# Two more blocks of the down projection as seven products, each set split over three ring groups

## The chip, the cores and the metric

The kernel runs on one core of a Trainium2 chip. The metric is the device time of one execution in microseconds, as the median of several runs; before the change it is 2212.57 us (2211.82 to 2212.94, three runs).

## The reference

Two layers of a decoder trunk over 256 tokens (two tiles of 128) of 2048 features in float32. A layer is a token mixer between `w_in` and `w_out`, a layer norm, a gated feed-forward network with a causal convolution, and a second layer norm. The change touches the last product of the network:

```python
h = silu(conv(x @ w_gate)) * (x @ w_up)      # 256 x 5632
x = layer_norm(ALPHA * x + h @ w_down, ln2_g, ln2_b)   # w_down: 5632 x 2048
```

Float32 products are made of two parts: an operand is split into a high part (rounded by ScalarE) and a low part (the rest, by VectorE), and TensorE (PE) sums high x high, high x low and low x high. So every product is three matmuls.

## The kernel before

**Ring groups.** The weights stream through a ring of six slots, `raw` (RING = 6). A group is 256 rows (two k tiles) by 512 columns, 512 KB. SP loads group n when PE has done group n - 6 (`load`, L438), ScalarE (ACT) makes the high part `whi` (`split_hi`, L651), VectorE (DVE) the low part `wlo` in place (`split_lo`, L922), and PE multiplies both token tiles by it (`rows_times_chunk`, L1394 to L1396): 2 tiles x 2 k tiles x 3 = 12 matmuls of 128x512.

**The down projection.** Output columns are four chunks c of 512, in two halves (chunks 0 and 1, chunks 2 and 3). The 44 k tiles are 22 pairs. A half needs every pair on both chunks: as groups that is two groups, 24 matmuls. Some pairs are done instead as a *set*: the 2x2 block product (two token tiles, two k tiles, two chunks) with seven products in place of eight (Strassen-Winograd), 7 x 3 = 21 matmuls (`set_of_products`, L1558 to L1560). Five pairs in the first half and four in the second are sets. `SETS_AT` holds the group numbers behind which PE does them; 70 groups are left in a layer.

**What a set needs.** Its weights come by two loads of 512 KB into `sraw` (L480): kk = 1 brings B21 and B22, kk = 0 brings B11 and B12. SP issues them behind the ring load six groups after the previous set's number; each waits for the previous set's products that read its slots (`LAST_READ`: two and four products). DVE forms the sums T1, T3, T2, T4 (`set_sum`), ACT seven high parts (`set_high`, L735), DVE seven low parts (`set_low`, L1066). Slots are reused, so `set_sum` waits for all seven products of the previous set (`set_used`). The other factors, S1 to S4, are sums of blocks of h: `form_sums`, `form_high`, `form_low`. They are formed in the first half and kept in `forms` for the second.

**Order.** Each engine runs its own loop `for n in range(DOWN)`. DVE's step n is `split_lo` of group n and then `set_steps(n)`; ACT's is `split_hi` and then its own `set_steps`. With a set at number a, DVE does `form_sums` at step a - 1, `set_sum(0)` and `form_low` at a, `set_sum(1)` and the low parts at a + 1; PE does the set behind group a. These two engines run ahead of PE as far as the ring and these waits allow.

**End of a half.** With `last` the last set's number, DVE at step last + 3 does `y_chunk` of the even chunk (L984), which waits for all products of the half, then `add_products` at last + 4 to last + 6 (L1000, L1003): eleven sums of 128x512 that add the product banks 4 to 7 into `xres`, the statistics of the even chunk (L1014), and `free_products`. `y_chunk` of chunk 1 comes three steps behind the chunk's end (L981, L990). The last five groups of a layer are done one token tile at a time (`skewed_end`). In the last layer ACT copies six pieces of the norm's gain and bias into banks freed by these sums, one a step from step 62 (`gain_or_bias`, L708).

## Time and profile before

| | us |
|---|---|
| median of three runs | 2212.57 |
| the profiled execution | 2212.4 |
| its span | 2210.4 |
| PE busy (99% of the span) | 2196.4 |
| DVE busy (69%) | 1527.7 |
| ACT busy (49%) | 1074.7 |
| granted share of TensorE's clock | 0.999 |

Busy time is the union of an engine's instructions within the span; matmuls are pipelined, so PE's own rate is read from the distance between their starts. The chain that ended last is 98% PE. The down projection runs at about 868 to 1102 us in the first layer and 1968 to 2198 us in the second.

### The profile page before, as it was taken

How to read it: one execution, taken by the hardware profiler on the slowest of the kernel's cores; microseconds unless marked ns; L12 is line 12 of the kernel's file. 1: busy time of each engine (PE TensorE's matmuls, PEld its weight loads, DVE VectorE, ACT ScalarE, POOL GpSimd, SP SyncE). 2: the span in 40 equal slices, each digit the busy share in tenths (PEclk: the TensorE clock that was granted, in tenths of full speed). 3: DMA queues.
4: the chain of work that ended last, by engine and by line, in shares of the span. 5: the costliest groups of instructions: out<-in, count | busy, mean ns of one | idle time of the engine just before them, and what ended most of it. 6: DMA issues, size and time to landing. Idle time of an engine off the chain costs nothing.

```text
span 2210.4 us, 28611 instructions
## 1 busy us (share of the span) xinstructions
PE 2196.4 (99%) x11370; PEld 1882.4 (85%) x11370; DVE 1527.7 (69%) x2034; ACT 1074.7 (49%) x1405; POOL 244.1 (11%) x250
## 2 busy tenths in 40 slices
PE   9999999999999999999999999999999999999998
PEld 7888888888888888888888888888888888888886
DVE  6655666776666666887785556767866676668877
ACT  5444555444444444544454454554444444445453
POOL 1751000130000000000008410002200000000001
PEclk9999999999999999999999999999999999999999
DMA  8655565666666666666665555656666666666665
GB/s 274 200 163 161 157 214 173 184 190 189 191 190 191 191 191 211 207 193 200 208 195 169 165 162 150 222 173 190 190 189 188 188 189 191 190 213 202 197 201 178
DMA packets 210213, 420.94 MB, mean 190 GB/s; under 512 B 13056, under 2 KB 15136, under 8 KB 209056
## 3 DMA queue, kind: packets, MB, share of 16 engines
q1 hardware_dynamic: 207216, 406.37, 59.0%
q0 software_dynamic: 2432, 12.22, 1.6%
q8 instruction: 90, 1.47, 0.3%
q10 hardware_dynamic: 432, 0.52, 0.1%
q14 instruction: 43, 0.35, 0.0%
HBM read 416.97 MB, written 2.10 MB: 190 GB/s over the span
## 4 chain that ended last, share of the span: by engine, by line
PE 98%; DVE 1%; DMA 0%; ACT 0%; issue 0%; POOLq 0%; POOL 0%; SPq 0%; DVEq 0%
PE ps L1508 29%; PE ps L1512 15%; PE ps L1396 15%; PE ps L1394 15%; PE ps L1395 15%; PE ps L1560 1%; PE ps L1559 1%; PE ps L1558 1%; PE ps L1439 1%; PE ps L1657 1%; PE ps L1631 1%; PE ps L1608 1%; DMA raw<-in_w_in_dram 0%; PE ps L1664 0%; PE ps L1382 0%; PE ps L1677 0%
## 5 line engine op out<-in xcount | busy, mean ns | idle before, releaser
L922 DVE TENSOR_TENSOR wlo<-raw,whi 128x1024 fp32r<-128x1024 f32 x731 | 921.8, 1272 | 500.8 <-ACT whi L651 495.2
L651 ACT ACTIVATE whi<-raw 128x1024 fp32r<-128x1024 f32 x731 | 767.0, 1058 | 714.7 <-DMA raw<-in_w_up_dram 218.5
L1508 PE MATMUL ps<-xT,whi 128*128 128x512 f32 x2816 | 657.3, 390 | 0.0
L1508 PEld LDWEIGHTS ps<-xT,whi 128*128 128x128 f32 x2816 | 522.4, 188 | 104.6 <-ACT qkT L672 0.4
L1394 PE MATMUL ps<-whi,xT 128*128 128x512 f32 x920 | 368.8, 401 | 0.0
L1396 PE MATMUL ps<-whi,xT 128*128 128x512 f32 x920 | 359.1, 390 | 0.0
L1395 PE MATMUL ps<-wlo,xT 128*128 128x512 f32 x920 | 358.2, 389 | 0.0
L1512 PEld LDWEIGHTS ps<-xT,wlo 128*128 128x128 f32 x2816 | 350.5, 192 | 7.5
L1512 PE MATMUL ps<-xT,wlo 128*128 128x256 f32 x2816 | 352.8, 283 | 0.0
L1394 PE MATMUL ps<-whi,hT 128*128 128x512 f32 x552 | 214.7, 389 | 0.0
L1395 PE MATMUL ps<-wlo,hT 128*128 128x512 f32 x552 | 214.7, 389 | 0.0
L1396 PE MATMUL ps<-whi,hT 128*128 128x512 f32 x552 | 214.7, 389 | 0.0
L1396 PEld LDWEIGHTS ps<-whi,xT 128*128 128x128 f32 x920 | 172.7, 188 | 37.1
L1395 PEld LDWEIGHTS ps<-wlo,xT 128*128 128x128 f32 x920 | 173.0, 188 | 34.1
L1394 PEld LDWEIGHTS ps<-whi,xT 128*128 128x128 f32 x920 | 172.9, 188 | 33.5 <-issue 0.2
L386 POOL TENSOR_TENSOR spare<-spare 128x1 f32<-128x1 f32 x6 | 3.0, 502 | 1198.7 <-PE ps L1560 1139.5
L1395 PEld LDWEIGHTS ps<-wlo,hT 128*128 128x128 f32 x552 | 103.6, 188 | 21.6
L1394 PEld LDWEIGHTS ps<-whi,hT 128*128 128x128 f32 x552 | 103.6, 188 | 21.5
L1396 PEld LDWEIGHTS ps<-whi,hT 128*128 128x128 f32 x552 | 103.6, 188 | 21.4
L735 ACT ACTIVATE shi<-sraw 128x512 fp32r<-128x512 f32 x126 | 74.9, 625 | 76.5 <-DMA sraw<-in_w_down_dram 58.3
L520 POOL TENSOR_TENSOR xres<-xres,lnb 128x512 f32<-128x512 f32 x32 | 52.3, 1633 | 323.7 <-PE ps L1512 270.1
L1066 DVE TENSOR_TENSOR slo<-sraw,shi 128x512 fp32r<-128x512 f32 x126 | 77.4, 685 | 0.6
(237 smaller groups left out, 1586.5 us busy)
## 6 DMA issues: line engine op xcount, KB each, us to landing
raw<-in_w_gate_dram SPq DMA_DIRECT2D x176, 512.0 KB, 4.0
raw<-in_w_up_dram SPq DMA_DIRECT2D x176, 512.0 KB, 4.0
raw<-in_w_in_dram SPq DMA_DIRECT2D x175, 512.0 KB, 3.7
raw<-in_w_down_dram SPq DMA_DIRECT2D x140, 512.0 KB, 3.7
raw<-in_w_out_dram SPq DMA_DIRECT2D x64, 512.0 KB, 3.8
sraw<-in_w_down_dram SPq DMA_DIRECT2D x36, 512.0 KB, 5.6
xres<-in_x_dram POOLq DMA_DIRECT2D x4, 512.0 KB, 6.0
lnb<-in_ln_g_dram POOLq DMA_DIRECT2D x2, 1024.0 KB, 7.6
```

Of the source, the lines that this page charges most:

```text
L520: ins = pool.tensor_tensor(xres[:, t, cols], xres[:, t, cols], lnb1[:, a, cols], (ALU.mult, ALU.add)[a])
L651: act.activation(whi[:, s, :, :], raw[:, s, :, :], ACT.Copy).then_inc(hi_done, 1)
L735: act.activation(shi[:, SLOT[name], :], sraw[:, SLOT[name], :], ACT.Copy).then_inc(set_hi, 1)
L922: dve.tensor_tensor(wlo[:, s, :, :], raw[:, s, :, :], whi[:, s, :, :].bitcast(F32), ALU.subtract)\
L1066: dve.tensor_tensor(slo[:, SLOT[name], :], sraw[:, SLOT[name], :], shi[:, SLOT[name], :].bitcast(F32), ALU.subtract).then_inc(set_lo, 1)
L1394: pe.matmul(ps[:, bank, :], hi, whi[:, s, kk, :], start=start and kk == 0, stop=False)
L1395: pe.matmul(ps[:, bank, :], hi, wlo[:, s, kk, :], start=False, stop=False)
L1396: ins = pe.matmul(ps[:, bank, :], lo, whi[:, s, kk, :], start=False, stop=stop and kk == GK - 1)
L1439: ins = pe.matmul(ps[:, in_banks(0)[t], :], xT[:, GK * j + kk, part, t * P:(t + 1) * P], w[:, j % RING, kk, :], start=False, stop=j == GC ...
L1508: return pe.matmul(ps[:, bank, :], whi[:, s, kk, m * P:(m + 1) * P], xT[:, kt, :, :].rearrange("p a s -> p (a s)"), start=kt == 0, stop=kt ...
L1512: return pe.matmul(ps[:, bank, 0:SEQ], wlo[:, s, kk, m * P:(m + 1) * P], xT[:, kt, 0, :], start=False, stop=False, skip_group_check=True)
L1558: pe.matmul(ps[:, bank, :], hi, shi[:, s, :], start=fresh, stop=False)
```

## The change

One more pair of each half and layer is done as a set: six and five, 66 groups a layer. In the first half sets stand four groups apart instead of five. PE does a set in three portions: three products behind group a, two behind a + 1, two behind a + 2. DVE and ACT take runs of neighbouring slots in one instruction: T1 and T3 in one subtraction of 1024 columns, the parts in runs of 1024, 1536 and 1024 columns. Which step holds which work is unchanged. `add_products` becomes seven wider instructions; it and `y_chunk` keep their steps (last + 3 to last + 6). Since 362 groups in a layer are no multiple of six, slots are counted over both layers. The copies of gain and bias come two a step. Forms get one more place. The diff, without the ring's renaming and the places of the forms:

```diff
-SETS_AT = ((9, 14, 19, 24, 29), (42, 46, 50, 54))
+SETS_AT = ((8, 12, 16, 20, 24, 28), (39, 43, 47, 51, 55))
...
-SET_STEP = [a - 1 for a in SET_AFTER]
+FORM_STEP = [a - 1 for a in SET_AFTER]
+SUM_STEP = SET_AFTER
 PRODUCTS = ("A12", "S4", "A11", "S3", "S1", "S2", "A22")
 FACTORS = ("B21", "B22", "B11", "T3", "T1", "T2", "T4")
 PER_SET = len(FACTORS)
-SUM_ORDER = ("T1", "T3", "T2", "T4")
+SLOT = {"T1": 0, "B11": 1, "B12": 2, "T3": 2, "B21": 3, "B22": 4, "T2": 5, "T4": 6}
+RUNS = ((3, 5), (0, 3), (5, 7))
+RUN_OF = [next(r for r, (lo, hi) in enumerate(RUNS) if lo <= SLOT[name] < hi) for name in FACTORS]
 LAST_READ = (4, 2)
-SLOT = {"B11": 0, "B12": 1, "T3": 1, "B21": 2, "B22": 3, "T1": 4, "T2": 5, "T4": 6}
+PORTIONS = ((0, 3), (3, 5), (5, 7))
 TARGET = (0, 2, 4, 7, 5, 6, 1)
-SUMS = (((4,), (4, 6, 5)), ((4, 6, 7), (4, 6, 7, 5)))
...
-GB_AT = 62
+GB_AT, GB_STEP = 62, 2
...
@@ -477,7 +495,7 @@
                             if layer + k > 0:
                                 sp.wait_ge(set_used, PER_SET * (set_count(layer, k) - 2) + LAST_READ[kk])
                             row = (GK * pair + kk) * P
-                            sp.dma_start(sraw[:, 2 * kk:2 * kk + 2, :].rearrange("p s n -> p (s n)"),
+                            sp.dma_start(sraw[:, 2 * kk + 1:2 * kk + 3, :].rearrange("p s n -> p (s n)"),
                                          w_down[layer, row:row + P, half * 2 * CW:(half + 1) * 2 * CW])\
                                 .then_inc(set_in[kk], 16)
...
-            def set_high(layer, k, part):
-
-                for i in ((0, 1), (2, 3, 4), (5, 6))[part]:
-                    name = FACTORS[i]
-                    if i == 0:
-                        act.wait_ge(set_in[1], 16 * set_count(layer, k))
-                    if i == 2:
-                        act.wait_ge(set_in[0], 16 * set_count(layer, k))
-                    if name in SUM_ORDER:
-                        act.wait_ge(set_sums, 4 * (set_count(layer, k) - 1) + SUM_ORDER.index(name) + 1)
-                    act.activation(shi[:, SLOT[name], :], sraw[:, SLOT[name], :], ACT.Copy).then_inc(set_hi, 1)
+            def set_high(layer, k, run):
+
+                count = set_count(layer, k)
+                if run == 0:
+                    act.wait_ge(set_in[1], 16 * count)
+                elif run == 1:
+                    act.wait_ge(set_in[0], 16 * count)
+                    act.wait_ge(set_sums, 3 * count - 2)
+                else:
+                    act.wait_ge(set_sums, 3 * count)
+                slots = slice(*RUNS[run])
+                act.activation(shi[:, slots, :], sraw[:, slots, :], ACT.Copy).then_inc(set_hi, 1)
...
-                for k, at in enumerate(SET_STEP):
-                    if k < PREPARED and n == at + 1:
+                for k in range(len(SETS)):
+                    if k < PREPARED and n == FORM_STEP[k] + 1:
                         form_high(layer, k)
-                    if n == at + 1:
+                    if n == SUM_STEP[k]:
                         set_high(layer, k, 0)
-                    if n == at + 2:
+                    if n == SUM_STEP[k] + 1:
                         set_high(layer, k, 1)
                         set_high(layer, k, 2)
...
-                    if layer == DEPTH - 1 and 0 <= n - GB_AT < 2 * POOL_PIECE:
-                        gain_or_bias(layer, n - GB_AT)
+                    if layer == DEPTH - 1 and 0 <= n - GB_AT < 2 * POOL_PIECE // GB_STEP:
+                        for k in range(GB_STEP):
+                            gain_or_bias(layer, GB_STEP * (n - GB_AT) + k)
...
-            def add_products(layer, c, t):
-
-                cols = slice(c * CW, (c + 1) * CW)
-                if c % 2 == 0:
-                    wait_read(dve, layer, in_banks(c)[t], ("down", c))
-                for i, bank in enumerate(SUMS[t][c % 2]):
-                    if i == 0 and c % 2 == 1:
-                        link(dve.scalar_tensor_tensor(xres[:, t, cols], xres[:, t, cols], ALPHA, ps[:, bank, :],
-                                                      ALU.mult, ALU.add))
-                    else:
-                        link(dve.tensor_tensor(xres[:, t, cols], xres[:, t, cols], ps[:, bank, :], ALU.add))
+            def add_products(layer, half, part):
+
+                a, both = slice(2 * half * CW, (2 * half + 1) * CW), slice(2 * half * CW, (2 * half + 2) * CW)
+                b = slice((2 * half + 1) * CW, (2 * half + 2) * CW)
+                tokens = lambda bank: ps[:, bank, :].unsqueeze(1).broadcast_to([P, TT, CW])
+                second = xres[:, 1, both].rearrange("p (c s) -> p c s", c=2)
+                if part == 0:
+                    for t in range(TT):
+                        wait_read(dve, layer, in_banks(2 * half)[t], ("down", 2 * half))
+                    dve.scalar_tensor_tensor(xres[:, :, b], xres[:, :, b], ALPHA, tokens(4), ALU.mult, ALU.add)
+                    link(dve.tensor_tensor(xres[:, :, a], xres[:, :, a], tokens(4), ALU.add))
+                if part == 1:
+                    link(dve.tensor_tensor(second, second, tokens(6), ALU.add))
+                    link(dve.tensor_tensor(second, second, tokens(7), ALU.add))
+                if part == 2:
+                    link(dve.tensor_tensor(xres[:, 0, b], xres[:, 0, b], ps[:, 6, :], ALU.add))
+                    link(dve.tensor_tensor(xres[:, :, b], xres[:, :, b], tokens(5), ALU.add))
...
             def set_sum(layer, k, part):
 
-                done = 4 * (set_count(layer, k) - 1)
+                count = set_count(layer, k)
                 slot = lambda name: sraw[:, SLOT[name], :]
                 if part == 0:
                     for kk in range(GK):
-                        dve.wait_ge(set_in[kk], 16 * set_count(layer, k))
-                    if layer + k > 0:
-                        dve.wait_ge(set_used, PER_SET * (set_count(layer, k) - 1))
-                    dve.tensor_tensor(slot("T1"), slot("B12"), slot("B11"), ALU.subtract).then_inc(set_sums, 1)
-                    dve.wait_ge(set_sums, done + 1)
-                    dve.tensor_tensor(slot("T3"), slot("B22"), slot("B12"), ALU.subtract).then_inc(set_sums, 1)
+                        dve.wait_ge(set_in[kk], 16 * count)
+                    if count > 1:
+                        dve.wait_ge(set_used, PER_SET * (count - 1))
+                    dve.tensor_tensor(sraw[:, 0:3:2, :], sraw[:, 2:5:2, :], sraw[:, 1:3, :], ALU.subtract)\
+                        .then_inc(set_sums, 1)
                 else:
+                    dve.wait_ge(set_sums, 3 * count - 2)
                     dve.tensor_tensor(slot("T2"), slot("B22"), slot("T1"), ALU.subtract).then_inc(set_sums, 1)
-                    dve.wait_ge(set_sums, done + 3)
+                    dve.wait_ge(set_sums, 3 * count - 1)
                     dve.tensor_tensor(slot("T4"), slot("B21"), slot("T2"), ALU.subtract).then_inc(set_sums, 1)
 
-            def set_low(layer, k, part):
-
-                for i in ((0, 1), (2, 3, 4, 5, 6))[part]:
-                    name = FACTORS[i]
-                    if i == 0:
-                        dve.wait_ge(set_sums, 4 * set_count(layer, k))
-                    dve.wait_ge(set_hi, PER_SET * (set_count(layer, k) - 1) + i + 1)
-                    dve.tensor_tensor(slo[:, SLOT[name], :], sraw[:, SLOT[name], :],
-                                      shi[:, SLOT[name], :].bitcast(F32), ALU.subtract).then_inc(set_lo, 1)
+            def set_low(layer, k):
+
+                count = set_count(layer, k)
+                dve.wait_ge(set_sums, 3 * count)
+                for run in range(len(RUNS)):
+                    slots = slice(*RUNS[run])
+                    dve.wait_ge(set_hi, len(RUNS) * (count - 1) + run + 1)
+                    dve.tensor_tensor(slo[:, slots, :], sraw[:, slots, :], shi[:, slots, :].bitcast(F32),
+                                      ALU.subtract).then_inc(set_lo, 1)
 
             def set_steps(layer, n):
 
                 for half in range(2):
-                    summed, c = SETS_AT[half][-1] + 3, 2 * half
+                    summed = SETS_AT[half][-1] + 3
+                    if n == summed:
+                        y_chunk(layer, 1, 2 * half, in_banks(2 * half))
                     if n == summed + 1:
-                        for t in range(TT):
-                            add_products(layer, c, t)
+                        add_products(layer, half, 0)
                     if n == summed + 2:
-                        chunk_stats(c)
-                        add_products(layer, c + 1, 0)
+                        add_products(layer, half, 1)
+                        chunk_stats(2 * half)
                     if n == summed + 3:
-                        add_products(layer, c + 1, 1)
+                        add_products(layer, half, 2)
                         free_products()
                 if n == DOWN_ENDS[1] + LAG:
                     y_chunk(layer, 1, 1, in_banks(1))
-                for k, at in enumerate(SET_STEP):
-                    if k < PREPARED and n == at:
+                for k in range(len(SETS)):
+                    if n == SUM_STEP[k]:
+                        set_sum(layer, k, 0)
+                    if k < PREPARED and n == FORM_STEP[k]:
                         form_sums(layer, k)
-                    if n == at + 1:
-                        set_sum(layer, k, 0)
-                    if k < PREPARED and n == at + 1:
+                    if k < PREPARED and n == FORM_STEP[k] + 1:
                         form_low(layer, k)
-                    if n == at + 2:
+                    if n == SUM_STEP[k] + 1:
                         set_sum(layer, k, 1)
-                        set_low(layer, k, 0)
-                        set_low(layer, k, 1)
-                for half in range(2):
-                    if n == SETS_AT[half][-1] + 3:
-                        y_chunk(layer, 1, 2 * half, in_banks(2 * half))
+                        set_low(layer, k)
...
-            def set_of_products(layer, k):
+            def set_of_products(layer, k, portion):
 
                 half, pair = SETS[k]
-                if half == 0:
+                if half == 0 and portion == 0:
                     pe.wait_ge(hform_lo, pair_count(layer, pair))
-                if k == 0:
+                if k == 0 and portion == 0:
                     pe.wait_ge(h_full, layer * PAIRS + PAIRS)
-                for i, (name, factor) in enumerate(zip(PRODUCTS, FACTORS)):
+                for i in range(*PORTIONS[portion]):
+                    name, factor = PRODUCTS[i], FACTORS[i]
...
-                    pe.wait_ge(set_lo, PER_SET * (set_count(layer, k) - 1) + i + 1)
...
-                    if n in SET_AFTER:
-                        set_of_products(layer, SET_AFTER.index(n))
+                    for portion in range(len(PORTIONS)):
+                        if n - portion in SET_AFTER:
+                            set_of_products(layer, SET_AFTER.index(n - portion), portion)
```

## Rows read from the trace of the kernel before

**Rows 1.** TensorE's waits in the whole run: us in total, times, longest.

```profile
PE ps L1367 <- DVE prob L897: 2.3, 1, 2.3
PE ps L1382 <- DVE xres L1155: 2.1, 6, 0.5
PE ps L1439 <- ACT whi L651: 0.7, 1, 0.7
```

**Rows 2.** Timeline, PE, last product of a set: start us, duration, instruction.

```profile
973.24 0.39 PE L1558 MATMUL ps<-shi,hT 128*128 128x512 f32 x1
...
973.92 0.39 PE L1394 MATMUL ps<-whi,hT 128*128 128x512 f32 x1
```

**Rows 3.** Timeline, VectorE, behind the first half's last set; brackets: idle before, releaser.

```profile
974.22 1.28 DVE L984 SCALAR_TENSOR_TENSOR xres<-xres,ps 128x512 f32<-128x512 f32 x2 [3.99 <-PE ps L1560]
975.43 1.22 DVE L922 TENSOR_TENSOR wlo<-raw,whi 128x1024 fp32r<-128x1024 f32 x1
976.56 2.84 DVE L1003 TENSOR_TENSOR xres<-xres,ps 128x512 f32<-128x512 f32 x4
...
980.58 1.28 DVE L1014 BATCH_NORM_STATS2 stats<-xres 128x6 f32<-128x512 f32 x2
...
988.48 1.23 DVE L922 TENSOR_TENSOR wlo<-raw,whi 128x1024 fp32r<-128x1024 f32 x1 [0.43 <-DVE xres L1003]
```

**Rows 4.** Timeline, PE, start of ring group 36.

```profile
990.24 0.39 PE L1394 MATMUL ps<-whi,hT 128*128 128x512 f32 x1
```

**Rows 5.** Timeline, VectorE, chunk 1 of the down projection evacuated.

```profile
990.76 1.28 DVE L981 TENSOR_TENSOR xres<-xres,ps 128x512 f32<-128x512 f32 x2
...
993.28 2.36 DVE L922 TENSOR_TENSOR wlo<-raw,whi 128x1024 fp32r<-128x1024 f32 x2
```

**Rows 6.** Timeline, VectorE, a one-input operation 1024 wide.

```profile
1097.51 0.81 DVE L1155 TENSOR_SCALAR xres<-xres,mv,lns 128x1024 f32<-128x1024 f32 x1
```

**Rows 7.** Timelines, VectorE and PE: a release and the matmul behind it.

```profile
376.60 0.41 DVE L1155 TENSOR_SCALAR xres<-xres,mv,lns 128x256 f32<-128x256 f32 x1
...
377.06 0.44 PE L1382 MATMUL ps<-ident,xres 128*128 128x128 f32 x2 [0.53 <-DVE xres L1155]
```

**Rows 8.** Timeline, ScalarE, last layer: gain and bias copies between splits.

```profile
2176.07 0.58 ACT L708 ACTIVATE ps<-mix 128x512 f32<-128x512 f32 x1
2176.59 1.05 ACT L651 ACTIVATE whi<-raw 128x1024 fp32r<-128x1024 f32 x1
```

**Rows 9.** Loads: PE, SP and ScalarE timelines; landing times; the page's issues.

```profile
1024.92 0.39 PE L1558 MATMUL ps<-shi,hT 128*128 128x512 f32 x1
...
1026.47 1.70 SPq L480 DMA_DIRECT2D sraw<-in_w_down_dram  x2
...
DMA to landing us min/median/max: 4.8/5.6/8.8
...
868.71 0.37 SPq L438 DMA_DIRECT2D raw<-in_w_down_dram  x1
...
875.15 1.06 ACT L651 ACTIVATE whi<-raw 128x1024 fp32r<-128x1024 f32 x1 [3.06 <-DMA raw<-in_w_down_dram]
...
raw<-in_w_down_dram SPq DMA_DIRECT2D x140, 512.0 KB, 3.7
```

**Rows 10.** Timelines, VectorE and ScalarE, a set of the second half prepared.

```profile
1033.47 0.69 DVE L1051 TENSOR_TENSOR sraw<-sraw 128x512 f32<-128x512 f32 x1 [4.12 <-DMA sraw<-in_w_down_dram]
...
1034.81 1.22 DVE L922 TENSOR_TENSOR wlo<-raw,whi 128x1024 fp32r<-128x1024 f32 x1
...
1037.39 4.30 DVE L1066 TENSOR_TENSOR slo<-sraw,shi 128x512 fp32r<-128x512 f32 x7
...
1034.24 1.84 ACT L735 ACTIVATE shi<-sraw 128x512 fp32r<-128x512 f32 x3
```

**Rows 11.** Timeline, VectorE, form_low in the first half.

```profile
888.90 0.55 DVE L1037 TENSOR_TENSOR forms<-hform,forms 128x384 fp32r<-128x384 f32 x1
...
889.57 1.22 DVE L922 TENSOR_TENSOR wlo<-raw,whi 128x1024 fp32r<-128x1024 f32 x1
```

More of the change, by code:

```diff
@@ L67, in down_group, with ring_slot, ring_fill @@
     return c, n - first, n - first + len(SETS_AT[c // 2])
-LAYER_FILLS = GROUPS // RING
+def ring_slot(layer, n):
+    return (layer * GROUPS + n) % RING
+def ring_fill(layer, n):
+    return (layer * GROUPS + n) // RING + 1
 LAG = 3
@@ L410, in third_form, with three_forms @@
                 return hT[:, GK * pair, :, P:SEQ]
-            return forms[:, 3 * PREPARED + pair - len(SETS_AT[1]), :, :]
+            return forms[:, KT - 1, :, :]
+        def three_forms(pair):
+            if 3 * pair + 3 <= KT:
+                return forms[:, 3 * pair:3 * pair + 3, :, :]
+            return forms_end[:, :, :, :]
         def operand(pair, name):
@@ L417, in operand @@
             if name in ("S1", "S2", "S4"):
-                return forms[:, 3 * pair + ("S1", "S2", "S4").index(name), :, :]
+                return three_forms(pair)[:, ("S1", "S2", "S4").index(name), :, :]
             t, kk = int(name[1]) - 1, int(name[2]) - 1
@@ L430, in load @@
             def load(w, layer, moving, n, row, col):
-                s = (moving + n) % RING
+                s = ring_slot(layer, moving + n)
                 wait_groups(sp, layer, moving + n + 1 - RING)
@@ L645, in split_hi @@
             def split_hi(layer, moving, n):
-                s = (moving + n) % RING
-                act.wait_ge(raw_in[s], layer * (LAYER_FILLS * 16) + ((moving + n) // RING + 1) * 16)
+                s = ring_slot(layer, moving + n)
+                act.wait_ge(raw_in[s], 16 * ring_fill(layer, moving + n))
                 wait_groups(act, layer, moving + (n + 1 - RING))
@@ L918, in split_lo @@
             def split_lo(layer, moving, n):
-                s = (moving + n) % RING
+                s = ring_slot(layer, moving + n)
                 dve.wait_ge(hi_done, layer * GROUPS + moving + (n + 1))
@@ L1387, in rows_times_group @@
             def rows_times_group(layer, n, stationary, kts, bank, t, start, stop, second_tile=None):
-                s, toks = n % RING, slice(t * P, (t + 1) * P)
+                s, toks = ring_slot(layer, n), slice(t * P, (t + 1) * P)
                 for kk, kt in enumerate(kts):
@@ L1442, in by_readiness, with half_group @@
                 ins.then_inc(pe_used, 1)
-            def half_group(n, stationary, pair, bank, c0, start, stop):
-                s, toks = n % RING, slice(P, 2 * P)
+            def half_group(layer, n, stationary, pair, bank, c0, start, stop):
+                s, toks = ring_slot(layer, n), slice(P, 2 * P)
                 for kk in range(GK):
@@ L1460, in halved_end @@
                 for i, pair in enumerate(pairs):
-                    ins = half_group(n0 + i, stationary, pair, bank, 0, False, i == HALVED - 1)
+                    ins = half_group(layer, n0 + i, stationary, pair, bank, 0, False, i == HALVED - 1)
                 ins.then_inc(half_tile, 1)
@@ L1467, in halved_end @@
                 for i, pair in enumerate(pairs):
-                    half_group(n0 + i, stationary, pair, late, HW, i == 0, i == HALVED - 1).then_inc(pe_used, 1)
+                    half_group(layer, n0 + i, stationary, pair, late, HW, i == 0, i == HALVED - 1).then_inc(pe_used, 1)
             def skewed_end(layer, which, n0, stationary, pairs, banks):
@@ L1501, in first_gate @@
                     for kk in range(GK):
-                        long_product(BASE_FFN % RING, kk, kk, m, m)
+                        long_product(ring_slot(layer, BASE_FFN), kk, kk, m, m)
                     for kk in range(GK):
-                        ins = short_product(BASE_FFN % RING, kk, kk, m, m)
+                        ins = short_product(ring_slot(layer, BASE_FFN), kk, kk, m, m)
                 ins.then_inc(pe_used, 1)
@@ L1553, in set_of_products @@
                         wait_free(pe, layer, bank, ("prod", half))
-                    pe.wait_ge(set_lo, PER_SET * (set_count(layer, k) - 1) + i + 1)
+                    pe.wait_ge(set_lo, len(RUNS) * (set_count(layer, k) - 1) + RUN_OF[i] + 1)
                     a, s = operand(pair, name), SLOT[factor]
```

15 lines of the change are left out of this document (8 added, 7 removed).

## The prediction

> **What bounds the kernel now.** I read the page's busy shares first, then the list of what TensorE waits for, then the timelines of PE, DVE, ACT and SP around the sets. PE is busy for 2196.4 of 2210.4 us and the three waits that it has anywhere sum to 5.1 us, none of them in the down projection [rows 1]. There it starts one 128x512 matmul every 0.227 us: three of them from 973.24 to 973.92 [rows 2]. So a ring group (12 matmuls) is 2.72 us, a set (21) is 4.76 us, and what is left to gain is matmuls. What can be lost is the lead of DVE, which makes the low parts that PE multiplies. That lead is thin in one place. At the end of each half DVE waits for the last product of the last set (idle 3.99 us, start 974.22, which is 0.30 us after the set's end at 973.92), and then does the evacuation and eleven product sums with ring groups in between [rows 3]. The low part of group 36 is done at 988.48 + 1.23 = 989.71, and PE starts that group at 990.24 [rows 3, 4]: 0.53 us of slack, the smallest in the phase. It hangs on DVE having done groups 30, 31 and 32 before it waits.
>
> **What is removed.** A pair done as groups is 2 x 12 = 24 matmuls, as a set 21. Two pairs a layer, two layers: 4 x 3 = 12 matmuls, 12 x 0.227 = 2.7 us less on PE. Loads are equal (two groups of 512 KB against two halves of a set of 512 KB). DVE's merged operations save it time, but PE waits for no DVE there now, so by itself that is worth nothing.
>
> **Step A, the ends of the halves.** The last set (after groups 28 and 55) now ends behind group 30 (57), since its third portion stands there. y_chunk is still at step last + 3, that is behind the split of group 31 (58), and it still waits for all seven products. DVE then has one group in hand, not three: 2 x 2.72 = 5.44 us less lead, where the slack was 0.53.
>
> I lay DVE's work out from E, the end of the third portion. A 128x1024 operation takes 1.22 us and the next may start 1.14 after it (two splits in 2.36 [rows 5]); linked, so that the next waits for its end, I count 1.25. A 128x512 is 0.72 linked (four in 2.84) and 0.60 unlinked, the two bn_stats 1.28 and the link's 0.03 [rows 3]. The new sums are 1024 wide with a broadcast or strided operand, which no row shows. From below they can't beat 0.81 us, the 1024-wide tensor_scalar [rows 6]; from above two linked halves cost 1.44. I take 1.22, since the split is the same two-input operation at that width. y_chunk starts at 0.30, split 32 at 1.51 (ends 2.73), part 0 at 2.65 and 3.79, split 33 at 5.04 (ends 6.26), part 1 at 6.18 and 7.43 with statistics at 8.68, split 34 at 9.99 (ends 11.21), part 2 at 11.13 (512) and 11.85 (1024), the four releases (0.43, the idle ahead of 988.48 [rows 3]), split 35 at 13.50 (ends 14.72). In the first half y_chunk 1 follows (990.76 to 993.28, 2.52 [rows 5]) and split 36 ends at 18.38. PE, unhindered, would start group 32 at 2.72, 33 at 5.44, 34 at 8.16, 35 at 10.88, 36 at 13.60. The lateness is 0.0, 0.8, 3.1, 3.8, 4.8 us; it doesn't add up, its largest value is the stall: 4.78, and 0.15 us from a release to a matmul (the DVE piece of 376.60 took 0.41 and PE began at 377.06 [rows 7], 0.05 behind; I allow 0.1 more for the refilled pipeline). First half: 4.9 us.
>
> In the second half the last five groups are taken one token tile at a time, 1.36 us each: group 61 is wanted at 8.16, 62 at 9.52, 63 at 10.88, 65 at 13.60. Split 62 ends at 14.72: 5.20 + 0.15 = 5.35 us. In the last layer ACT's six copies of gain and bias now come two a step from step 62 and wait for the banks freed near 13.1. A copy holds ACT 0.52 us until the next starts and a split 1.05 [rows 8], of which 0.1 overlaps; so a step of two copies and a split is 2.0 us. The high part of 65 ends at 19.3, its low part at 20.5: 6.9 + 0.15 = 7.1 us. Before, the copies came one a step. **Step A is 4.9 + 4.9 + 5.35 + 7.1 = 22.3 us.**
>
> **Step B, set to set.** Sets now follow each other every four groups in both halves, 15.64 us from start to start. From the start of a set's first portion (9 matmuls, 2.04 us): group to 4.76, second portion to 6.12, group to 8.84, third portion to 10.20, two groups to 15.64, next set. DVE's first sum of the next set waits for two things.
> - All seven products: 10.20 + 0.30 = 10.50.
> - The load of B11 and B12, which SP may issue after the fourth product. That product is the first of portion two, ends at 5.44 and not at 2.72 any more, and SP follows 0.19 us behind (set start 1024.92, the first set load two products and 0.19 later at 1026.47 [rows 9]), so 5.63. The raw load queued behind it goes out half a microsecond later. Landing takes 4.8 to 8.8 us, median 5.6 [rows 9]; I take 5.4 for this second load of a pair, which no longer has the first close in front (there it went out at 1026.47 + 1.36 and DVE used it at 1033.47, 5.6 us [rows 9, 10]). So 11.05. From below: 4.8 or less, and the products decide. From above: a ring load with two set loads close behind it, issued 868.71, was used at 875.15, 6.4 us [rows 9].
>
> Then, on DVE without a pause: sum of 1024 (1.14), split of the next group (1.14), T2 and T4 (two linked of 512, 1.44), low of run 0 (1.14), low of run 1. Run 1 is 1536 wide: no less than 1.22, no more than three of 512 (0.60 + 0.60 + 0.69 = 1.89; seven took 4.30 [rows 10]); I take 1.22 + (1.22 - 0.69) = 1.76. Together 6.62, to 17.67. In the first half form_low stands behind the sum: 888.90 to 889.57, 0.67 [rows 11], to 18.34. ACT's high part of run 1 (three of 512 took 1.84 [rows 10]) starts when the sum is done and hides under it. PE wants B11 for the third product at 15.64 + 1.36 = 17.00. Stall with 0.15: 0.82 in the second half, 1.49 in the first. Five intervals in the first half and four in the second, two layers: 10 x 1.49 + 8 x 0.82 = **21.5 us**. The wait that makes it sits inside portion one, so it pushes portion two and the next load: it comes back every interval.
>
> What queues behind these waits: on SP the raw load of the next group, half a microsecond behind the set load, whose split DVE reaches only after the whole chain above; on ACT, behind run 2, the split of group a + 2, which needs T4 and run 2's high part (near 16) while DVE still makes low parts until 18; on PE everything. The first set of a half has no set close in front of it, and its loads are long there; I cost it nothing.
>
> **A rule against the trace.** That ring load took 6.4 us with two set loads behind it, against a median of 3.7 for ring loads of the same size [rows 9], so I count neighbours as slowing a transfer. The Trainium skill (DMA: Bandwidth & Descriptors, Queues, rings and completion order) says that each DMA engine consumes descriptors in ring order, so a load issued behind should not take from one in front. By that rule the sum is the first rival below.
>
> **Sum.** The profiled execution took 2212.4 us (span 2210.4), 0.2 under the median of 2212.57. 2212.4 - 2.7 + 22.3 + 21.5 = **2253.5 us**, 1.9% slower.
>
> **Rivals.**
> 1. The set load is alone and quick (4.8 or less), the products decide at 10.50: 0.27 and 0.94 an interval, 10 x 0.94 + 8 x 0.27 = 11.6 instead of 21.5, 2243.6 us. For it: it goes out when the loads ahead have landed. Against: it carries 512 KB beside 512 KB of raw, and no set load took less than 4.8. Chance 0.22.
> 2. It takes a microsecond longer, 6.4: 18 more, 2271 us. Chance 0.09.
> 3. The wide operations run at the 0.81 us of the tensor_scalar: step B falls to about 1, step A by 5 x 0.41 for each end, 8.2: 2212.4 - 2.7 + 14.1 + 1 = 2225 us. Against it stands the two-input split at the same width, 1.22 [rows 3, 5]. With 1.44 instead, it is some 13 more than my sum. Chance 0.05.
> 4. PE slows after the gaps. At the lower of its two clocks (1.2 GHz) a matmul would take 0.45 us and not 0.227 [rows 2]. If each half's end brought 5 us at that pace, half of it is lost: 4 x 2.6, 2264 us. The gaps here come in pieces of 1 to 3 us; the granted share was 0.999 through the waits of 0.5 and 0.7 us [rows 1], and no row has longer ones behind the start. Chance 0.05. The Trainium skill (TensorE: Matmul & The Clock Gate, HAM oscillation) holds that idle gaps let the clock fall to half.
> 5. The other side: DVE keeps its lead and the 2.7 us are kept, 2209.7 us, no change that can be told. Its place is the wait in y_chunk: if work behind it (the sums, 1.2 us wide each) were hidden by slack that I don't see, or the waits in the order I read don't bind. It decides at an end-of-half lateness of zero, 4.8 us from what I work out. For it: the merging relieves DVE by about 0.9 us at each end and PE waits for nothing now. Chance 0.12.
>
> **How the numbers follow.** My forecast has 0.45, with its own range 2246 to 2262 (landing 5.0 to 5.9). Range for 8 in 10: 2238 to 2268, holding it, rivals 1 and 4 and the near part of 2. A change below 0.2% (4.4 us) can't be told from none here. Faster by more can't come from 2.7 us: 0.02. Within 0.2% is rival 5: 0.11. Slower: 0.87.
>
> **What would show it.** After: PE idle 20 to 45 us in the down projection, in four clumps of about 5 us behind the last set of each half (released by DVE's split, in small pieces) and one piece of 0.8 to 1.5 us inside the first portion of each later set, released by the low of run 1. DVE's wait ahead of the first sum ends with the set's landing (rival 1: with PE's last product). The 1024-wide sums show 1.2 us. Step A is wrong if PE doesn't idle in groups 32 to 36; step B if portion one runs 2.04 us unbroken. The whole is wrong if PE's waits stay near 5 us.

## The result, and the profile after

The changed kernel takes **2244.19 us** (2243.83 to 2244.87, four runs), the kernel before beside it 2212.46 (2211.82 to 2212.94, four): ratio 1.0145, 95% interval 1.0133 to 1.0157. It is 31.7 us slower. The profiled execution took 2244.87, and the accounts below are made against its span: 2242.8 - 2210.4 = 32.4 us more.

From the page of the kernel after: PE is busy longer by 13.9 us, though it does less.

```profile
span 2242.8 us, 28467 instructions
PE 2210.3 (99%) x11358; PEld 1879.3 (84%) x11358; DVE 1531.3 (68%) x1954; ACT 1067.7 (48%) x1341; POOL 247.5 (11%) x250
sraw<-in_w_down_dram SPq DMA_DIRECT2D x44, 512.0 KB, 4.2
```

All of the loss lies in the down projection. In the first layer it took 248.5 us against 233.4, in the second 250.5 against 233.3; what comes before and behind it has kept its length. The list of what PE waits for (engine, what it makes, line, releaser: us in total, times, longest), answering to [rows 1]:

```profile
PE ps L1417 <- DVE wlo L942: 14.2, 12, 2.0
PE ps L1582 <- DVE slo L1092: 4.6, 10, 0.5
PE ps L1390 <- DVE prob L917: 2.3, 1, 2.3
PE ps L1405 <- DVE xres L1178: 1.8, 4, 0.5
PE ps L1462 <- ACT whi L669: 0.3, 1, 0.3
```

The first two rows are new: step A (groups released by DVE's split) and step B (a set released by its low part). They hold 18.8 us. The rest of the loss doesn't show there. Behind a wait the next matmul starts 0.30 to 0.35 us after the first instead of 0.227 and is booked as busy, and short delays (a start 0.35 to 0.5 us behind the one before) are in no row of the list. So I measured stalls from one start to another.

**The ends of the halves.** DVE's timeline behind the first half's last set (us from the span's start, duration, line, operation, count, in brackets the idle time before and its releaser) answers to [rows 3] (L1022 and L1023 are the first two of the merged sums):

```profile
986.68 1.28 DVE L1004 SCALAR_TENSOR_TENSOR xres<-xres,ps 128x512 f32<-128x512 f32 x2 [5.93 <-PE ps L1584]
987.88 1.22 DVE L942 TENSOR_TENSOR wlo<-raw,whi 128x1024 fp32r<-128x1024 f32 x1
989.01 1.21 DVE L1022 SCALAR_TENSOR_TENSOR xres<-xres,ps 128x1024 f32<-128x1024 f32 x1
990.15 1.21 DVE L1023 TENSOR_TENSOR xres<-xres,ps 128x1024 f32<-128x1024 f32 x1
991.39 1.23 DVE L942 TENSOR_TENSOR wlo<-raw,whi 128x1024 fp32r<-128x1024 f32 x1
...
996.36 1.23 DVE L942 TENSOR_TENSOR wlo<-raw,whi 128x1024 fp32r<-128x1024 f32 x1
...
999.87 1.23 DVE L942 TENSOR_TENSOR wlo<-raw,whi 128x1024 fp32r<-128x1024 f32 x1 [0.43 <-DVE xres L1029]
...
1003.52 2.36 DVE L942 TENSOR_TENSOR wlo<-raw,whi 128x1024 fp32r<-128x1024 f32 x2
```

E is 986.37. The chunk's evacuation starts 0.31 behind it, the splits of groups 32 to 35 at 1.51, 5.02, 9.99 and 13.50, that of 36 at 17.15: the layout of the prediction to two hundredths. PE, in the same place of the second layer, where E is 2100.88 (groups 33 to 36):

```profile
2107.19 0.50 PE L1417 MATMUL ps<-whi,hT 128*128 128x512 f32 x1 [0.46 <-DVE wlo L942]
...
2112.15 0.50 PE L1417 MATMUL ps<-whi,hT 128*128 128x512 f32 x1 [1.95 <-DVE wlo L942]
...
2115.66 0.50 PE L1417 MATMUL ps<-whi,hT 128*128 128x512 f32 x1 [0.49 <-DVE wlo L942]
...
2119.31 0.50 PE L1417 MATMUL ps<-whi,hT 128*128 128x512 f32 x1 [0.62 <-DVE wlo L942]
```

Starts from E, beside the unhindered start and DVE's forecast lateness:

| group | unhindered | forecast late | first layer | second layer |
|---|---|---|---|---|
| 33 | 5.44 | 0.8 | 6.30 | 6.31 |
| 34 | 8.16 | 3.1 | 11.27 | 11.27 |
| 35 | 10.88 | 3.8 | 15.72 | 14.78 |
| 36 | 13.60 | 4.8 | 18.45 | 18.43 |

So group 36 is 4.8 us late in each first half, and the next one, behind the spread matmuls of the refill, 5.0 us (21.29 and 21.30 from E against 16.32). In the second halves the first tile of group 65 starts at 18.97 and 21.12 against 13.60: 5.4 and 7.5. The four ends cost 22.8 us.

**Set to set.** DVE's timeline for one set of the first half, then PE's where the set starts (L1582 is the first matmul of a product, L1584 the last):

```profile
903.58 1.23 DVE L1077 TENSOR_TENSOR sraw<-sraw 128x1024 f32<-128x1024 f32 x1 [4.11 <-PE ps L1584]
904.72 0.55 DVE L1063 TENSOR_TENSOR forms<-hform,forms 128x384 fp32r<-128x384 f32 x1
905.39 1.22 DVE L942 TENSOR_TENSOR wlo<-raw,whi 128x1024 fp32r<-128x1024 f32 x1
906.53 0.68 DVE L1081 TENSOR_TENSOR sraw<-sraw 128x512 f32<-128x512 f32 x1
907.24 0.69 DVE L1083 TENSOR_TENSOR sraw<-sraw 128x512 f32<-128x512 f32 x1
907.97 4.03 DVE L1092 TENSOR_TENSOR slo<-sraw,shi 128x1024 fp32r<-128x1024 f32 x3
```

```profile
909.34 0.47 PE L1582 MATMUL ps<-shi,hT 128*128 128x512 f32 x1 [0.46 <-DVE slo L1092]
...
910.57 0.39 PE L1584 MATMUL ps<-shi,forms 128*128 128x512 f32 x1
910.92 0.50 PE L1582 MATMUL ps<-shi,hT 128*128 128x512 f32 x1
911.25 0.39 PE L1583 MATMUL ps<-slo,hT 128*128 128x512 f32 x1
```

DVE's wait ahead of the sum is ended by PE's product, not by the landing [rows 10]. The chain has the forecast's steps, but PE is held twice, ahead of the first product (low of run 0) and of the third (low of run 1: 910.57 to 910.92 is 0.35, not 0.227). Of the 0.95 us that an interval of the first half costs, 0.71 are lost at the first product and 0.25 at the third. The third product in the second half, where 0.37 and 0.34 stand in place of two times 0.227:

```profile
1048.56 0.39 PE L1584 MATMUL ps<-shi,forms 128*128 128x512 f32 x1
1048.93 0.50 PE L1582 MATMUL ps<-shi,hT 128*128 128x512 f32 x1
1049.27 0.40 PE L1583 MATMUL ps<-slo,hT 128*128 128x512 f32 x1
```

That is 0.26 us, and with the few hundredths ahead of the first product an interval there costs 0.29. Set to set costs 10 x 0.95 + 8 x 0.29 = 11.8 us.

**The sum:** -2.7 + 22.8 + 11.8 = 31.9 us, measured 32.4 in the span and 31.7 in the medians. Half a microsecond of the span isn't placed.

**The loads.** SP's timeline, and the landing times of all set loads, answering to [rows 9]:

```profile
910.98 4.68 SPq L498 DMA_DIRECT2D sraw<-in_w_down_dram  x2
...
915.71 0.43 SPq L456 DMA_DIRECT2D raw<-in_w_down_dram  x1
...
DMA to landing us min/median/max: 3.3/4.2/7.9
```

The second load of a pair (issued 915.33, ring load 0.4 us behind it) landed at 918.76, 3.4 us later; its like took 3.3 to 4.0 in every set but a layer's first (7.2 and 7.9). The first load of a pair took 4.1 to 5.4, 6.1 to 7.1 in the first set of a half.

**The clock.** The view by stretches (PE, PEld, DVE, ACT, POOL busy us and instructions, then TensorE's granted clock, DMA share, GB/s):

```profile
core 0: us, PE busy (x) PEld busy (x) DVE busy (x) ACT busy (x) POOL busy (x), PEclk, DMA share, GB/s
990.00:998.50 8.50, 6.09 (x25) 4.42 (x24) 8.33 (x10) 2.12 (x2) 0.00 (x0) 0.99 0.60 177
998.60:1001.50 2.90, 2.90 (x8) 2.30 (x7) 2.47 (x3) 2.01 (x2) 0.00 (x0) 0.50 0.06 23
...
2217.00:2223.50 6.50, 4.83 (x12) 3.50 (x12) 4.00 (x4) 6.00 (x9) 0.00 (x0) 0.50 0.00 1
```

In the down projection it fell to its lower level twice: from 998.3 for 3.4 us, behind the pieces of idle time of the first layer's first end (the longest 2.0, ended 997.64), and from 2216.8 for 6.8 us in the last end. Matmuls there start every 0.427 us. A third fall, from 2237.3, lies behind the down projection, and the kernel before has its like, from 2205.8.

### The profile page after: what moved, and what is told of

The parts are those of the page before. It is cut to its first block, busy times and chain, and to the rows that moved or that the text cites. A ratio compares the mean times of both kernels' runs of the same rounds, so it can differ in the third digit from the quotient of the medians.

```text
span 2242.8 us, 28467 instructions
## 1 busy us (share of the span) xinstructions
PE 2210.3 (99%) x11358; PEld 1879.3 (84%) x11358; DVE 1531.3 (68%) x1954; ACT 1067.7 (48%) x1341; POOL 247.5 (11%) x250
## 4 chain that ended last, share of the span: by engine, by line
PE 93%; DVE 5%; issue 1%; DMA 0%; ACT 0%; POOLq 0%; POOL 0%; DVEq 0%; SPq 0%
PE ps L1531 29%; PE ps L1535 15%; PE ps L1417 13%; PE ps L1419 13%; PE ps L1418 13%; PE ps L1582 2%; PE ps L1584 2%; PE ps L1583 2%; DVE wlo L942 1%; PE ps L1462 1%; PE ps L1681 1%; PE ps L1655 1%; DVE slo L1092 1%; DVE sraw L1077 1%; PE ps L1632 1%
## 5 line engine op out<-in xcount | busy, mean ns | idle before, releaser
L942 DVE TENSOR_TENSOR wlo<-raw,whi 128x1024 fp32r<-128x1024 f32 x723 | 907.8, 1266 | 492.9 <-ACT whi L669 488.4
L669 ACT ACTIVATE whi<-raw 128x1024 fp32r<-128x1024 f32 x723 | 755.0, 1057 | 643.2 <-DMA raw<-in_w_gate_dram 208.6
L1417 PE MATMUL ps<-whi,hT 128*128 128x512 f32 x520 | 206.1, 396 | 14.2 <-DVE wlo L942 14.2
L1419 PE MATMUL ps<-whi,hT 128*128 128x512 f32 x520 | 204.1, 392 | 0.0
L1418 PE MATMUL ps<-wlo,hT 128*128 128x512 f32 x520 | 203.9, 392 | 0.0
L754 ACT ACTIVATE shi<-sraw 128x1024 fp32r<-128x1024 f32 (+1 forms) x66 | 79.3, 1201 | 131.2 <-DVE sraw L1077 62.9
L1417 PEld LDWEIGHTS ps<-whi,hT 128*128 128x128 f32 x520 | 98.5, 189 | 41.4 <-DVE wlo L942 20.3
L1419 PEld LDWEIGHTS ps<-whi,hT 128*128 128x128 f32 x520 | 98.5, 189 | 21.1
L1418 PEld LDWEIGHTS ps<-wlo,hT 128*128 128x128 f32 x520 | 98.6, 190 | 20.2
L1092 DVE TENSOR_TENSOR slo<-sraw,shi 128x1024 fp32r<-128x1024 f32 (+1 forms) x66 | 88.6, 1397 | 0.7
```

The source lines that it names most:

```text
L669: act.activation(whi[:, s, :, :], raw[:, s, :, :], ACT.Copy).then_inc(hi_done, 1)
L754: act.activation(shi[:, slots, :], sraw[:, slots, :], ACT.Copy).then_inc(set_hi, 1)
L942: dve.tensor_tensor(wlo[:, s, :, :], raw[:, s, :, :], whi[:, s, :, :].bitcast(F32), ALU.subtract)\
L1092: dve.tensor_tensor(slo[:, slots, :], sraw[:, slots, :], shi[:, slots, :].bitcast(F32), ALU.subtract).then_inc(set_lo, 1)
L1417: pe.matmul(ps[:, bank, :], hi, whi[:, s, kk, :], start=start and kk == 0, stop=False)
L1418: pe.matmul(ps[:, bank, :], hi, wlo[:, s, kk, :], start=False, stop=False)
```

## Experiments

**Portions undone.** The change with each set done in one piece behind its own group:

```diff
-                        if n - portion in SET_AFTER:
-                            set_of_products(layer, SET_AFTER.index(n - portion), portion)
+                        if n in SET_AFTER:
+                            set_of_products(layer, SET_AFTER.index(n), portion)
```

> The changed kernel with six and five sets, but all three portions of a set behind its own group. Lead theory (the portions end a set two groups later, so DVE loses two groups of lead at each half's end and waits 5.4 us longer for the previous set's last product): both waits go. Ends of halves: 0.53 us slack before, plus some 0.9 from the merged sums, no stall; in the last layer the copies, still two a step, make ScalarE late for the last groups, 1.6 us. Set to set: product wait at 4.76 + 0.30, load issued at 2.91 and landing 5.4 later at 8.3, chain 7.3, wanted at 17.0: no stall. 2212.4 - 2.7 + 1.6 = 2211.3 us; 2209.7 if the copies hide. Rival, density (sets four groups apart and more of them are what DVE can't carry, portioned or not): PE keeps 20 us or more of waits, 2235 us or above.

Measured 2211.24 (2211.07 to 2212.16), ratio 0.9997 [0.9988, 1.0006]. In the down projection PE is held only at the very end, twice (by starts the copies cost it 1.6 us there); and DVE's wait is ended by the landing again. Three views: PE's waits, DVE's waits in 860 to 1110, landing times.

```profile
PE ps L1417 <- DVE wlo L942: 0.7, 2, 0.3
...
DVE sraw L1077 <- DMA sraw<-in_w_down_dram: 30.0, 9, 7.1
...
DMA to landing us min/median/max: 4.7/5.6/7.4
```

The portions make the whole loss; eleven sets a layer, four groups apart, cost PE nothing. The third row returns the landing to 5.6 as in [rows 9]: in one piece, the first load of the pair goes out 1.36 us ahead of the second.

**Nine sets, with portions and without.** Both have the old places; the second also has the edit above, each set in one piece, and so keeps of the change the merged instructions and the copies two a step.

```diff
-SETS_AT = ((8, 12, 16, 20, 24, 28), (39, 43, 47, 51, 55))
+SETS_AT = ((9, 14, 19, 24, 29), (42, 46, 50, 54))
```

> The changed kernel with the five and four sets of the kernel before, at their old places, in three portions. Lead theory: no gain of matmuls; ends of the first half as in the changed kernel, 4.9 us each; ends of the second half bound four steps from the skewed end, where groups are wanted every 2.72 us: 3.9 + 0.15 = 4.0 each; set to set nothing in the first half (five groups apart), 3 x 0.27 a layer in the second. 2212.4 + 9.8 + 8.0 + 1.6 = 2231.9 us. Density rival: old spacing, so about 2212.5 us.

> The old five and four sets, all portions behind the set's own group: what is left of the change is the merged instructions of DVE and ScalarE. Lead theory: PE waited for nothing there, so the merging is worth nothing: 2212.5 us, within 1 us of the kernel before; the slack of group 36 grows from 0.5 to about 1.4 us. Density rival: the same. If merging had a cost or a gain of its own on the path, it shows here.

Measured 2231.6 (2229.96 to 2232.84), 1.0087 [1.0073, 1.0101], and 2212.23 (2211.55 to 2212.44), 0.9999 [0.9991, 1.0008]. The difference, 19.4 us, is mostly step A. In the portioned one the ends are late by 4.8, 4.0, 4.9 and 4.8, together 18.5, and six intervals of the second halves, still four groups apart, cost 0.29 each, 1.7 (20.2 by this trace; its run was 1.2 us above the median). Of the two new rows of PE's waits only the first is left:

```profile
PE ps L1417 <- DVE wlo L942: 10.3, 9, 2.0
```

Behind these 4.8 stands luck. The split that binds is done at 14.7 from E in all four ends, and chunk 1's evacuation, which made the 4.9 of the changed kernel's first halves, comes a group later here, so VectorE alone makes 4.0 in each. That is what the first layer's second half has, with the clock up (group 61 starts at 14.74). In the other three ends the clock fell, for 3.4 us each, and made PE the later one by 0.8 to 0.9 us; group 61 of the second layer starts at 15.68. So of the 18.5 us, 16.0 are VectorE's lateness and 2.5 the clock's, and the forecast of 4.9 for the first halves was right for a wrong reason (view by stretches of the last end, columns as above):

```profile
2192.60:2195.90 3.30, 3.30 (x8) 2.62 (x9) 2.84 (x3) 1.37 (x3) 0.00 (x0) 0.50 0.38 146
```

The merging by itself is worth nothing that can be told from none. In one piece the low part of group 36 is done at 988.40, 1.6 us ahead of PE (0.5 before).

**The evacuation two steps later,** in the first half:

```diff
-                    summed = SETS_AT[half][-1] + 3
+                    summed = SETS_AT[half][-1] + (5, 3)[half]
...
-                if n == DOWN_ENDS[1] + LAG:
+                if n == DOWN_ENDS[1] + LAG + 2:
```

> The changed kernel with portions, but in the first half y_chunk, the sums and chunk 1's evacuation stand two DVE steps later (last + 5 to last + 8, chunk 1 at its end + 5), which gives the two groups of lead back. Lead theory: 4.8 to 4.9 us less in each layer, 2244.2 - 9.8 = 2234.4 us, and no wait of PE in groups 32 to 36. Rival (the wait is DVE's load of work, not where it stands): the stall moves two groups on and stays, within 2 us of 2244.2.

Measured 2236.66 (2234.92 to 2238.0), 1.011 [1.0096, 1.0124]: 7.5 us won of 9.8. Groups 32 to 36 start at 2.72, 5.44, 8.16, 10.88 and 13.60 from E in both layers, without any lateness, so the reason is right. From there to the next set's end 0.8 us is lost again in the first layer and 0.4 in the second: DVE is late for the second half's first set, which the evacuation now crowds. By starts the trace has 8.5 us won; its run was 0.4 us under the median. PE at that set in the first layer, where 0.4 us is lost at product 1 and 0.4 at product 3 (the first two matmuls of each start 0.52 and 0.34, 0.50 and 0.30 behind the one before):

```profile
1010.62 0.39 PE L1419 MATMUL ps<-whi,hT 128*128 128x512 f32 x1
1011.14 0.50 PE L1582 MATMUL ps<-shi,hT 128*128 128x512 f32 x1
...
1012.41 0.40 PE L1584 MATMUL ps<-shi,forms 128*128 128x512 f32 x1
1012.91 0.47 PE L1582 MATMUL ps<-shi,hT 128*128 128x512 f32 x1
```

**`form_low` ahead of the sum.** If DVE stands waiting for PE there, 0.67 us of its work can be done in the wait:

```diff
+                    if k < PREPARED and n == FORM_STEP[k]:
+                        form_sums(layer, k)
+                    if k < PREPARED and n == FORM_STEP[k] + 1:
+                        form_low(layer, k)
                     if n == SUM_STEP[k]:
                         set_sum(layer, k, 0)
```

> The changed kernel; form_low stands ahead of the first sum in DVE's step instead of behind it, so that DVE does it while it waits for the previous set's last product. Lead theory, step B: the chain behind that wait is 0.67 us shorter in the ten intervals of the first half, whose stall falls from 0.94 to 0.27 us: 2244.2 - 6.7 = 2237.5 us. Rival (the stall inside the first portion is a restart cost of PE at the portion's own wait, not the length of DVE's chain): no change, 2244.2 us within 1.

Measured 2238.3 (2237.07 to 2239.16), 1.0118 [1.0104, 1.0132]: 5.9 us less than the change, 6.7 expected. In the trace all ten intervals of the first half fall from 0.95 to 0.29 us, 6.6 together. PE's list has lost its second new row:

```profile
PE ps L1417 <- DVE wlo L942: 13.8, 12, 2.0
```

So `form_low` in the chain makes the difference between 0.95 and 0.29.

**The load one product later.** The prediction had the landing as the later of the two releasers. Then holding the second load back by a product, a matmul group of 0.68 us, must cost at each interval; if the products decide, it costs nothing.

```diff
-LAST_READ = (4, 2)
+LAST_READ = (5, 2)
```

> The changed kernel; the second load of a set (B11, B12) waits for five products of the previous set instead of four, so it goes out 0.68 us later, at 6.31. My forecast's step B (the load decides, landing 5.4 later): every one of the 18 intervals gets 0.68 longer, 2244.2 + 12.2 = 2256 us. What the changed kernel's trace says instead (it lands 3.5 later, at 9.8, and the previous set's last product at 10.5 decides): no change, 2244.2 us within 1.

Measured 2245.95 (2244.3 to 2246.88), 1.0153 [1.0136, 1.017]: 1.8 us above the change, where "within 1" was expected, but the intervals overlap, and the 12.2 us by which the landing would show are out. In the trace (span 2242.3, against 2242.8) every one of the 18 intervals costs what it did, 0.95 and 0.29; the load went out 0.7 us later and landed in 3.5 to 4.2. DVE in 895 to 980 still waits for the product:

```profile
DVE sraw L1077 <- PE ps L1584: 17.1, 5, 4.6
```

**Two portions,** three and four products behind two groups. All products are done a group earlier, which gives back 2.72 us of lead everywhere:

```diff
-PORTIONS = ((0, 3), (3, 5), (5, 7))
+PORTIONS = ((0, 3), (3, 7))
```

> The changed kernel with two portions, three products behind the set's group and four behind the next, so a set ends one group later than in one piece and one earlier than in three. Lead theory, by the size of the dose: set to set the products are out at 7.48 + 0.30 and the load lands at 5.63 + 3.5 = 9.15, chain 7.29 to 16.44, wanted at 17.00: no stall. Ends: 4.78 - 2.72 + 0.15 = 2.2 in each first half, 2.6 in the first layer's second half, 4.4 in the last layer's. 2212.4 - 2.7 + 2.2 + 2.2 + 2.6 + 4.4 = 2221.1 us. Rival (each portion costs by itself, since PE switches banks and waits between groups): half way, 2228 us.

Measured 2221.44 (2221.21 to 2221.63), 1.0042 [1.0028, 1.0056]. PE waits at the ends alone, and less; DVE's wait (895 to 980) is the landing's again:

```profile
PE ps L1417 <- DVE wlo L942: 7.7, 13, 1.9
...
DVE sraw L1077 <- DMA sraw<-in_w_down_dram: 11.5, 5, 3.1
```

**The copies of gain and bias moved** behind the last split, out of the last end. I tried it on three kernels, in one piece, as changed, and in two portions:

```diff
-                    if layer == DEPTH - 1 and 0 <= n - GB_AT < 2 * POOL_PIECE // GB_STEP:
-                        for k in range(GB_STEP):
-                            gain_or_bias(layer, GB_STEP * (n - GB_AT) + k)
+                if layer == DEPTH - 1:
+                    for k in range(2 * POOL_PIECE):
+                        gain_or_bias(layer, k)
```

> All portions behind the set's own group, and the six copies of gain and bias behind the last group's split instead of two a step. Lead theory: the last 1.6 us of waits (last groups of the last layer, released by VectorE) go, and the twelve matmuls are all gained: 2211.24 - 1.6 = 2209.6 us, 0.12% under the kernel before. Rival (the copies are then late for the norm): 2211 us or more.

> The changed kernel with its portions, only the six copies moved behind the last group's split. Lead theory: the last end of a half becomes like that of the first layer, 5.4 us and not 7.5: 2244.2 - 2.1 = 2242.1 us; if TensorE's clock falls to half there and stays for the last groups, which DVE then no longer covers, up to 1 us of it is lost: 2243.1. Rival (what is late there is the raw loads, beside the norm's gain and bias loads): no change, 2244.2 us.

> Two portions, and the six copies behind the last group's split. Clock theory (moving the copies gained nothing with three portions because TensorE's clock was granted at half there, so that PE took the place of ScalarE as the bound; with two portions the end's waits are shorter and the clock stayed at full): the copies' 1.6 to 2.0 us now show, 2221.4 - 1.8 = 2219.6 us. Rival (the copies never cost anything, the last groups are late for another reason): 2221.4 us within 0.7.

Measured: in one piece 2209.39 (2208.89 to 2210.54), 0.9988 [0.9979, 0.9997]; as changed 2244.51 (2244.25 to 2246.32), 1.0148 [1.0133, 1.0164]; in two portions 2219.91 (2219.34 to 2221.68), 1.0036 [1.0023, 1.0049]. The second missed: 2.1 us were expected and nothing came. Its trace says why. DVE does the last four splits one behind the other (its timeline), done at 2222.6 (E is 2204.50), and PE should follow; but the clock is at its lower level until 2223 (view by stretches, columns as above):

```profile
2217.96 4.63 DVE L942 TENSOR_TENSOR wlo<-raw,whi 128x1024 fp32r<-128x1024 f32 x4 [0.43 <-DVE xres L1029]
```

```profile
2216.50:2223.00 6.50, 5.50 (x14) 3.85 (x13) 5.66 (x5) 5.36 (x9) 0.00 (x0) 0.50 0.00 1
2223.20:2227.00 3.80, 3.80 (x18) 3.15 (x17) 0.20 (x1) 0.00 (x0) 0.00 (x0) 1.00 0.00 0
```

The first tile of group 65 starts at 20.74 from E. In the same kernel's first layer, with the same order on DVE and the full clock, it starts at 18.96. So there the clock alone costs 1.8 us. With two portions the clock stays at 1.00 through the last end (2195 to 2202 below, with the copies moved), and moving the copies takes that tile from 20.60 to 18.96, 1.6 us; the medians say 1.5. From E on VectorE does the same work in these kernels, so for that tile there are four cases: neither 18.96, the copies alone 20.60, the clock alone 20.74, both (the changed kernel) 21.12.

```profile
2195.00:2202.00 7.00, 5.75 (x25) 4.78 (x26) 4.60 (x4) 5.22 (x9) 0.00 (x0) 1.00 0.00 1
```

The one-piece kernel with the copies moved is faster than the one with the copies in place, by 1.9 us, and than the kernel before, by 2.8 us (0.12%, interval 0.03 to 0.21%). It has the twelve matmuls less and no stall.

## Why the prediction was right, and where not

**What is removed:** right. The one-piece version with the copies moved is 2.8 us under the kernel before, measured beside it (2212.23); the twelve matmuls are 2.7.

**Step A:** right, 22.3 forecast and 22.8 measured. With nine sets the ends cost 18.5 us, 2.5 of them by the clock. Taking y_chunk's wait later removed it in the first half. The broadcast and strided sums took the 1.22 us chosen for them, so rival 3 and its 1.44 twin are out. The last end with its two copies a step took 7.5 where 7.1 was forecast. The forecast worked out the copies alone, and where the clock stays up they put that tile at 20.60 from E (two portions), 7.0 past 13.60. The other 0.5 us is the clock, which the sum didn't have. Either of the two would have made most of it, so removing one gave nothing.

**Step B:** that the sets hold each other up was right; which wait decides, and so the size, was not. 21.5 us were forecast and 11.8 measured, 9.7 too much. That is more than the error of 9.3 us (2253.5 against 2244.2), since step A was 0.5 short. The term that failed is "Landing takes ... I take 5.4 for this second load of a pair". It took 3.3 to 4.0. So the load of B11 and B12 is there at 5.63 + 3.5 = 9.1, or 9.6 at the longest, the products at 10.50 decide, and the interval costs 0.94 and 0.27 as rival 1 worked it out (measured 0.95 and 0.29). Rival 1's 2243.6 us is 0.6 from the median. Delaying that load by a product changed no interval in the trace, which excludes the landing as the releaser. The forecast also looked at run 1 alone. By its own numbers, with the products at 10.50, low of run 0 is done at 16.1 in the first half and PE wants it at 15.64; so most of the stall there, 0.71 of 0.95, stands ahead of the first product and not of the third. The size of the interval is the same. My bound "no set load took less than 4.8" was read from loads that all had another set load 1.36 us beside them. The change took this neighbour away; I named that, and gave it 0.2 us.

**A rule against the trace:** the rule was much nearer than my reading. The set load with a ring load 0.4 us behind it lands in 3.3 to 4.0 us, as quickly as ring loads alone, 3.7 in [rows 9]. In one piece the same load follows a set load by 1.36 us, and took 4.7 to 6.0 (7.1 once, in the first set of a half): with a load in front it took some 1.5 to 2 us more. The Trainium skill (DMA: Bandwidth & Descriptors, Queues, rings and completion order) says that a ring's descriptors are taken in order; the landing of that load agrees, and the sum by this rule was the one that came. It isn't the whole: the first load of a pair, behind a ring load in both kernels, took 4.1 to 5.4 with 4 us of nothing behind it and 4.8 to 6.1 with the second load 1.36 us behind, some 0.7 us more. In two portions, with the ring load 1.36 us in front as in one piece, it took 4.5 to 5.5. No run took apart what is behind a load from what it shares the time with.

**Rival 4, the clock:** it came, and was priced wrong. It didn't take half of each gap: the first fall cost nothing at the end of the clump, since DVE was later still (group 35 at 15.72 with it and 14.78 without, group 36 at 18.45 and 18.43). It binds only where DVE has caught up: in the last end 0.5 us beside the copies and 1.8 without them, and 0.8 to 0.9 in three ends with nine sets. The Trainium skill (TensorE: Matmul & The Clock Gate, HAM oscillation) has the fall to half after idle gaps, and the granted clock of 0.50 agrees.

**Rivals 2 and 5** are out: no second load took 6.4 us but those of a layer's first set (7.2 and 7.9), which held nobody up, and DVE's lead didn't hold.

My forecast for the likeliest case, 2246 to 2262, missed by 2 us. The wider range held the time because it reached to rival 1, to which I had given 0.22 against 0.45: what came was the rival, and not the case that I had thought likeliest.

## What to carry to other kernels

When work that another engine waits for is spread over time, count from its last piece: every wait for "all of it" moves by the whole spread, and what matters is the lead which the waiting engine had, not its busy share. A duration read from the trace belongs to its neighbourhood (what was queued in front of it), so before using it ask whether the change leaves that neighbourhood. If two causes can each make the same stall, taking one away shows nothing; look at the engine's clock and the next releaser before dropping the idea.

## What the runs showed of the hardware beyond what I expected

- A 512-KB load lands in 3.3 to 4.0 us with another queued 0.4 us behind it, and in 4.7 to 6.0 with a load of the same size 1.36 us in front of it (each half's first set apart).
- The granted clock fell to 0.50 behind clumps of idle pieces of at most 2 us each, for 3.4 and for 6.8 us. The same clump in the second layer (groups 34 to 36, pieces to 1.95 us) left it up; with only the copies moved it was the other way round, up in the first layer and down in the second (from 2113.9). So such a stall may or may not bring it, and no run shows what decides.
- VectorE's two-input operations of 1024 and 1536 columns in float32 took 1.22 and 1.75 us, those of 1024 with plain, broadcast or strided operands alike; ScalarE's copies 1.06 and 1.49. Merging three operations of 512 saves DVE 0.1 us.
